# A mixture of experts in a two-block network: experts by pairs on rounded weights, or by fours in plain float32 on column tiles

**Profiler page.** One profiled execution on the slowest core, in us unless ns is written; L12 is line 12 of the kernel. 1 busy time (PEld: TensorE's weight loads), 2 busy tenths in 40 slices (PEclk: granted clock), 3 DMA queues, 4 the chain that ended last, 5 costly groups with the idle time before them and its releaser, 6 DMA issues.

```text
span 2295.8 us, 30238 instructions
## 1 busy us (share of the span) xinstructions
PE 2063.4 (90%) x12316; PEld 1830.9 (80%) x12316; DVE 1258.2 (55%) x1555; ACT 1195.2 (52%) x1555; POOL 678.8 (30%) x362
## 2 busy tenths in 40 slices
PE   6976899899989999699988898999899887998997
PEld 6855777777777777599986787999899876888997
DVE  3554677667666676544459533444444477534443
ACT  4443567666666666544454444444544454444443
POOL 1201455645564464212213120222122122111221
PEclk9987899999999999899999899999999999999999
DMA  7412587777777787645542343445455533433551
GB/s 220 152 37 74 189 302 281 274 281 286 271 262 291 275 293 283 240 160 172 191 162 93 133 162 109 166 166 195 143 198 180 170 110 95 163 130 127 185 200 47
DMA packets 252332, 428.55 MB, mean 187 GB/s; under 512 B 10000, under 2 KB 136096, under 8 KB 252192
## 3 DMA queue, kind: packets, MB, share of 16 engines
q1 hardware_dynamic: 246304, 420.50, 52.7%
q10 hardware_dynamic: 5888, 6.08, 0.9%
HBM read 425.51 MB, written 1.05 MB: 186 GB/s over the span
## 4 chain that ended last, share of the span: by engine, by line
PE 75%; DVE 9%; POOL 9%; ACT 4%; issue 2%; ACTq 0%; DMA 0%; DVEq 0%
PE bank L437 22%; PE bank L438 21%; PE bank L439 21%; POOL chunk_lo L424 4%; PE bank L495 3%; PE bank L1221 3%; POOL scratch L1557 2%; PE bank L1276 2%; POOL w_small_lo L1550 1%; POOL w_small_hi L1550 1%; ACT chunk_hi L406 1%; DVE chunk_lo L415 1%; PE bank L768 1%; ACT gate_tok L464 1%; PE bank L1998 1%
## 5 line engine op out<-in xcount | busy, mean ns | idle before, releaser
L406 ACT ACTIVATE chunk_hi<-weights 128x1024 fp32r<-128x1024 f32 x800 | 839.1, 1058 | 440.4 <-PE bank L439 440.3
L415 DVE TENSOR_TENSOR chunk_lo<-weights,chunk_hi 128x1024 fp32r<-128x1024 f32 x600 | 792.8, 1337 | 451.4 <-ACT chunk_hi L406 449.5
L424 POOL TENSOR_TENSOR chunk_lo<-weights,chunk_hi 128x1024 fp32r<-128x1024 f32 x200 | 524.3, 2624 | 1456.0 <-ACT chunk_hi L406 1456.0
L437 PE MATMUL bank<-normed_T_hi,chunk_hi 128*128 128x256 f32 x1824 | 517.7, 284 | 1.4 <-DVE chunk_lo L415 1.4
L438 PE MATMUL bank<-normed_T_lo,chunk_hi 128*128 128x256 f32 x1824 | 516.8, 283 | 0.0
L439 PE MATMUL bank<-normed_T_hi,chunk_lo 128*128 128x256 f32 x1824 | 516.8, 283 | 0.0
L437 PE MATMUL bank<-chunk_hi,normed_T_hi 128*128 128x512 f32 x944 | 379.1, 402 | 63.7 <-POOL chunk_lo L424 43.0
L439 PE MATMUL bank<-chunk_hi,normed_T_lo 128*128 128x512 f32 x944 | 372.3, 394 | 0.0
L438 PE MATMUL bank<-chunk_lo,normed_T_hi 128*128 128x512 f32 x944 | 372.3, 394 | 0.0
L437 PEld LDWEIGHTS bank<-normed_T_hi,chunk_hi 128*128 128x128 f32 x1824 | 350.5, 192 | 5.5 <-DVE chunk_lo L415 1.5
L438 PEld LDWEIGHTS bank<-normed_T_lo,chunk_hi 128*128 128x128 f32 x1824 | 350.6, 192 | 3.2
(11 more groups left out here) (286 smaller groups left out, 2099.5 us busy)
## 6 DMA issues: line engine op xcount, KB each, us to landing
weights<-in_expert_w SPq DMA_DIRECT2D x192, 1024.0 KB, 5.9
weights<-in_ffn_w SPq DMA_DIRECT2D x132, 1024.0 KB, 5.2
weights<-in_w_in SPq DMA_DIRECT2D x32, 1024.0 KB, 5.2
weights<-in_xa_wkv SPq DMA_DIRECT2D x16, 1024.0 KB, 5.4
weights<-in_w_out SPq DMA_DIRECT2D x12, 1024.0 KB, 5.1
weights<-in_xa_wq SPq DMA_DIRECT2D x8, 1024.0 KB, 5.3
weights<-in_xa_wo SPq DMA_DIRECT2D x8, 1024.0 KB, 5.0
k_T<-in_mem ACTq DMA_DIRECT2D x2, 1024.0 KB, 4.8
```

Of the source, the lines that this page charges most:

```text
L406: e.activation(hi, source, ACT.Copy).then_inc(*rounded(n))
L415: e.tensor_tensor(lo, source, hi.bitcast(F32), ALU.subtract).then_inc(*rest_dve(n))
L424: e.tensor_tensor(lo, source, hi.bitcast(F32), ALU.subtract).then_inc(*rest_pool(n))
L437: e.matmul(out_ap, lhs.hi, rhs.hi, start=first, stop=False)
```

**Old kernel.**

| What | us |
|---|---|
| Median of three runs (2306.13 to 2307.17) | 2307.1 |
| The profiled execution's own time | 2297.99 |
| Its span, first to last instruction | 2295.8 |

**Task.**

```python
g_idx = argmax(x @ w_grp + b_grp)                  # one of 4 groups per token
e_logits = (x @ w_exp + b_exp)[the 8 experts of g_idx]
top_v, top_i = top_k(e_logits, 2)
gate = softmax(top_v) * g_prob
# each expert e, over the tokens that chose it:
hb = silu(xb @ w1[e]) * (xb @ w3[e])               # 1024 -> 512, twice
y = hb @ w2[e]                                     # 512 -> 1024
out[token] += gate * y
```

**Modification.** The expert weights leave the stream of units. Experts are worked on in eight groups of four, with 32 slots each, so that the four experts' slots make 128. Expert c of a group uses columns 32c to 32c+31 of TensorE's array: its 32 slots are the stationary operand, its weights stream past as plain float32, and its result lands on partitions 32c to 32c+31 of a bank that the four share. There is no rounding and no split of these weights. A unit is still 1 MB, but half of a weight is now cut so that a partition holds rows that follow each other in memory: one piece of 8 KB, where a partition had four pieces of 2 KB (w1, w3) or two of 4 KB (w2) before. The inputs and hidden values are dealt to partitions by the same turns (`k:D:DT`, `f:D_EXPERT:D_EXPERT // P`). Units land in 15 places of 1 MB: the six ring slots, the five chunk buffers, and `q_T`, `v_tok` and the two halves of `mix_T`. VectorE writes the one-hot matrices (four instructions a group), the first of them before the plan of extra blocks, which moves behind the first up-products. GpSimd has no work between the second norm and the end of the experts. The stream of units no longer runs ahead over the border into or out of the experts, but is begun again behind them (`act_split`, `dve_split`, `pool_split`).

```diff
-SLOTS = 64
+SLOTS = 32
+GROUP = P // SLOTS
+GROUPS = N_EXPERTS // GROUP
...
+def expert_parts(w):
+    tiles = w.rearrange("(p t) n -> p t n", p=P)
+    half = w.shape[0] // P // 2
+    return [tiles[:, h * half:(h + 1) * half, :] for h in range(2)]
...
+        expert_rooms = ([x[:, :] for x in ring] + [plain[:, :] for _, plain in chunk_rooms]
+                        + [flat(q_T[:, :, :]), flat(v_tok[:, :, :])] + [plain[:, :] for _, plain in mix_rooms])
...
+        expert_units = [(group, m, half, c, expert_parts(a[w][0][group * GROUP + c])[half])
+                        for group in range(GROUPS) for m, w in enumerate(("expert_w1", "expert_w3", "expert_w2"))
+                        for half in range(2) for c in range(GROUP)]
+        room_of = [(i - len(expert_units)) % N_ROOMS for i in range(len(expert_units))]
...
+                            done = e.matmul(b[:, k % 4 * P:(k % 4 + 1) * P], work[:, t, k:D:DT],
+                                            hots[group % 2][:, t * P:(t + 1) * P], start=(t == 0), stop=(t == TT - 1))
...
+            def up(group, m, half):
...
+                rooms = weights(group, m, half)
+                for j in range(4):
+                    k = 4 * half + j
+                    for c in range(GROUP):
+                        done = e.matmul(b[slots(c), :], x_group[group % 2][:, k, slots(c)],
+                                        rooms[c][:, j * 512:(j + 1) * 512], start=(k == 0), stop=(k == DT - 1))
+                done.then_inc(*pe_done(("experts", group, m, half)))
...
+                for j in range(2):
+                    f = 2 * half + j
+                    for column in range(2):
+                        for c in range(GROUP):
+                            done = e.matmul(bank(("down", group, column))[slots(c), :],
+                                            hidden_T[:, f * P:(f + 1) * P][:, slots(c)],
+                                            rooms[c][:, j * D + column * 512:j * D + (column + 1) * 512],
+                                            start=(f == 0), stop=(f == D_EXPERT // P - 1))
...
+            gather(0)
+            for group in range(GROUPS):
+                up(group, 0, 0)
+                if group == 0:
+                    extra_begun()
+                    extra_turned()
+                else:
+                    scatter(group - 1)
+                up(group, 0, 1)
+                if group == 0:
+                    extra_plan()
+                turn_gated(group)
+                up(group, 1, 0)
+                if group + 1 < GROUPS:
+                    gather(group + 1)
+                up(group, 1, 1)
+                turn_hidden(group)
+                down(group, 0)
+                down(group, 1)
+            scatter(GROUPS - 1)
...
+        def sp_experts(e):
...
+            for room, (group, m, half, _, source) in zip(room_of, expert_units):
+                for f in freed[room]:
+                    e.wait_ge(*f)
+                freed[room] = [pe_done.of(("experts", group, m, half))]
+                e.dma_start(expert_rooms[room].rearrange("p (a b) -> p a b", a=source.shape[1]), source).then_inc(
+                    expert_loaded[room], 16)
```

More of the change, by code:

```diff
@@ L1131, in build @@
         place = plan[:, 0:2 * N_EXPERTS].rearrange("p (t e) -> p t e", t=TT)
-        by_expert = plan[0:N_EXPERTS, 64:128]
+        by_expert = plan[0:N_EXPERTS, 64:72]
         count, more, above, start = (by_expert[:, i:i + 1] for i in range(4))
[L1134 to L1137, removed]
@@ L1167, in skip @@
[L1167 to L1168 removed]
+        owns, shift, below = (plan[0:N_EXPERTS, 72 + 16 * i:72 + 16 * i + EXTRA] for i in range(3))
+        shifts = plan[:, 128:128 + EXTRA]
+        both_T = gain_row[0:N_EXPERTS, 0:2 * T]
+        x_group = [scratch[2 + i][:, 0:DT * P].rearrange("p (k s) -> p k s", s=P) for i in range(2)]
+        silu_group, hidden_group = scratch[0][:, 0:512], scratch[0][:, 512:1024]
+        hidden_T = scratch[1][:, 512:1024]
+        result = gain_row
+        hots, gateds, backs = ([flat(attn[:, :, :])[:, 512 * i + T * j:512 * i + T * (j + 1)] for j in range(2)]
+                               for i in range(3))
@@ L1211, in gather, with extra_begun, extra_turned @@
-            def gather(pair):
+            def extra_begun():
+                b = pe_bank(e, "begun")
+                e.wait_ge(*dve_done.of("more"))
+                e.matmul(b[0:N_EXPERTS, 0:1], before_me[0:N_EXPERTS, 0:N_EXPERTS], more, start=True, stop=True).then_inc(
+                    *pe_done("begun"))
+            def extra_turned():
+                b = pe_bank(e, "both_T")
+                for t in range(TT):
+                    e.transpose(b[0:N_EXPERTS, t * P:(t + 1) * P], place[:, t, :], ident)
+                for t in range(TT):
+                    done = e.transpose(b[0:N_EXPERTS, T + t * P:T + (t + 1) * P], gates[:, t, :], ident)
+                done.then_inc(*pe_done("both_T"))
@@ L1272, in scatter @@
-                e.wait_ge(*dve_done.of(("result", pair)))
+                e.wait_ge(*act_done.of(("back", group)))
+                e.wait_ge(*act_done.of(("result", group, 0)))
+                e.wait_ge(*dve_done.of(("result", group, 1)))
                 for t in range(TT):
-                    for half in range(2):
-                        for i, r in enumerate((result_split.hi, result_split.lo)):
-                            done = e.matmul(banks[2 * t + half][:, :], back_split[pair % 2][:, t * P:(t + 1) * P],
-                                            r[:, half * 512:(half + 1) * 512], start=(pair == 0 and i == 0),
-                                            stop=(pair == PAIRS - 1 and i == 1), skip_group_check=True)
@@ L1279, in scatter @@
-                done.then_inc(*pe_done(("scatter", pair)))
-            pair_steps(skip, gather, up, scatter, turn_hot, down, turn_hidden)
+                    for column in range(2):
+                        done = e.matmul(banks[2 * t + column][:, :], backs[group % 2][:, t * P:(t + 1) * P],
+                                        result[:, column * 512:(column + 1) * 512], start=(group == 0),
+                                        stop=(group == GROUPS - 1), skip_group_check=True)
+                done.then_inc(*pe_done(("scatter", group)))
```

452 lines of the change are left out of this document (199 added, 253 removed).

**Estimate beforehand.** Loads, hidden before, were taken to become the bound: 177 units x 2.53 = 448 us after 243, residual done at 705 instead of 960.84, 1.8 lost behind; net −254.0, profiled 2044.0, plus 9.1 gives 2053 us, range 2028 to 2150.

**Outcome.** New time over old: 0.883, so faster.

The change takes 2038.7 us (median of four runs, 2030.7 to 2039.9), against 2306.6 us for the kernel before beside it: a ratio of 0.883, 95% interval 0.881 to 0.886. The forecast was 2053 us, with a range of 2028 to 2150. The profiled execution took 2030.7 us, its span is 2028.9, so in the profiles the gain is 2295.8 − 2028.9 = 266.9 us, where 254.0 were forecast.

A forecast was written before the change was run, and what follows sets the result against it.

The forecast's parts named there:

- The bound: Expert stretch: loads, 60.7 us a group against TensorE's 31 to 52, become the bound from an overlap of 1.8 upwards.
- rival without overlap: Expert products: column tiles do not overlap, TensorE needs 749 us, total 2337 us, slower than before; chance 0.06.
- rival at an overlap of 1.5: Expert products: column tiles overlap only 1.5 times, TensorE needs 85 + 443 = 528 us, total about 2116 us.
- The rest of a group: TensorE per group beside expert products: gather 3.5, scatter 3.5, transposes 0.7, uncovered wait 3; together 10.6 us.
- range of the partial overlaps: Rival for expert products: partial overlap of 1.2 to 1.8, or places that run dry, 2080 to 2250 us; partial overlap's chance 0.10.
- step 1: Start of expert loads: first unit enters ring slot 3 at 192.5 us; all 15 places full at 230.5.
- Step 3: First block of 16 products takes 10.4 us, four places free at 243; then 177 units take 448 us, landed at 693.
- step 2: Before the first expert product: slot_of at 224.0, one-hot matrix 0.5 us, gather 6.9, DVE and semaphores 1; product at 232.6.
- rival of a clock that stays at 1.2 GHz: Expert stretch: TensorE's times double, total 2070 us with four side by side, 2402 with two; chance with two 0.05.
- The loads' price: Expert units of 1 MB in 8 KB pieces: 415 GB/s, 2.53 us each; rival of 2.7 to 2.93 us, chance 0.10.
- Behind the experts: After the residual: DVE's three rests before the norm while ACT squares two tiles, 1.8 us lost.

The follow-up runs named there:

- e4: The change with the second half of each expert matrix left out, 96 units loaded instead of 192, same products: 1870.8 us (one run).
- e3: The change with every expert product issued twice into the same sum, same loads: 2053.6 us, ratio to the kernel before 0.891.
- e8: The change with each expert product over the whole array width, one after another, instead of in 32-row column tiles: 2347.4 us (one run).
- e2: The change with a block's products ordered one column tile after another instead of dealt over the four by turns: 2081.1 us (one run).
- after_again: The changed kernel unaltered, run once more beside the follow-up runs on the same chip: 2039.3 us, ratio to the kernel before 0.885.
- e7: The change with 11 places for units instead of 15: 2048.3 us, ratio to the kernel before 0.891.
- e6: The change with three more 1 MB places and columns put side by side by the copies that write them: 2029.0 us, ratio to the kernel before 0.881.
- e5: The change with 8 KB pieces kept but columns put side by side by the copies that write them: 2027.5 us, ratio to the kernel before 0.882.

**Why the prediction was right, point by point.**

| step | forecast | measured |
|---|---|---|
| first expert unit issued | 192.5 | 178.7 |
| all places full | 230.5 | 220.0 |
| first expert product | 232.6 | 230.9 |
| loads go on | 243 | 234.6 |
| 177 units, landing included | 450 us, to 693 | 446.3 us, to 681.0 |
| last block to residual | 12 us, to 705 | 12.8 us, to 693.8 |
| lost behind it | 1.8 us | 0.1 us |

- **The bound** was named rightly: loads from an overlap of 1.8 upwards. e4 and e3 show it from both sides. It was one mechanism with its turning point, and the runs stand on both sides of it. The rival without overlap was worked out at 2337 us, and e8 took 2347.4. The rival at an overlap of 1.5 was worked out at 528 us for TensorE, and e2, with 1.55 in a block, took 523.6; that these are so close is luck in part. The rest of a group was taken too small (next point), and blocks in a row cost less than 8.9 us each: (523.6 − 8 x 16) / 48 = 8.2. In time the two differ more, 2116 against 2081.1 us. The range of the partial overlaps (1.2 to 1.8, 2080 to 2250 us) does not follow from the prediction's own sum, which gives 2226 us at 1.2 and, at 1.8, no more than the forecast's 2053.
- **The rest of a group** was taken at 10.6 us and is about 16 (e4). Most of the difference is the gather, 3.5 us taken and 7.9 measured (L1236). In the change it lies under the loads and costs nothing; in e8 it shows: 48 blocks of 13.7 us and 8 times 16 are its 785 us.
- **Start, step 1, was misread** by 14 us. I took GpSimd's rest at 190.11 for that of the last w_out chunk. The kernel before rounds four chunks ahead, so that was an expert chunk's; the last w_out rest is the one before it:

```profile
176.79 2.44 POOL L424 TENSOR_TENSOR chunk_lo<-weights,chunk_hi 128x1024 fp32r<-128x1024 f32 x1 [52.13 <-ACT chunk_hi L406]
```

  It ends at 179.2, and in the new trace slot 3 is loaded at 178.7. The error cost nothing, since the places were full before the first block both in the forecast (230.5 against 232.6, 2 us to spare) and in the run (220.0 against 230.9).
- **Step 3's block was mis-sized**, and that is 6.7 of the 12.9 us by which the forecast was off: 10.4 us taken for the first block, 3.7 measured (230.9 to 234.6). With the 1.7 us of step 2 the loads went on 8.4 us earlier than 243. The block runs at 2.4 GHz already (starts 0.43 us apart) and at an overlap of four, not in between two and four: the granted clock was 0.50 up to 227 us and 1.00 from 228 on, while the gather still ran. In `after_again` it was 0.67 from 240 to 245 us and the block took 5.3 us, so the full clock there is not sure in every run. The rival of a clock that stays at 1.2 GHz falls with it: over the stretch the clock is 0.85.
- **Step 2** had two errors of opposite sign: the gather started 2.3 us sooner than taken (222.2 against 224.0 and 0.5 for the one-hot matrix), but from its start to the first expert product there were 8.7 us, not 7.9, since its records are 0.240 us apart, where 0.216 was taken (twice 0.108; below). The terms of the step add up to 232.4 and not 232.6; with that slip the product came 1.7 us early.
- **The loads' price** was right: 2.53 us taken, 446.3 / 177 = 2.52 measured over the whole, 2.49 where nothing disturbs them. The Trainium skill's 358 GB/s ("DMA: Bandwidth & Descriptors", Where 436 GB/s comes from) is not the bound here: the trace holds 421 GB/s for 350 us, on one core with nothing beside it. The Trainium skill's "Perfetto Trace Analysis", Roofline, allows a core alone up to some 435 GB/s, and with that the trace agrees.
- **Behind the experts** 0.1 us was lost, not 1.8: DVE's three rests end at 693.74 + 4.01 = 697.75, ACT's squares and its table load at 697.90, so the two run side by side to almost the same point. The forecast had left the table load out of ACT's side: 1.28 us behind the squares, before the change as well.
- **Sum:** 8.4 us from the restart, 3.7 from the loads and 1.7 behind, less 0.8 in the last block, are 13.0 us; the profiles differ from the forecast by 12.9. The median lies 8.0 us above the profiled run, 9.1 were taken.

**What to carry to other kernels.**

When the work that hides the loads goes away, cost the loads next: their price for the new piece, and how many are in before the first use, decide the rest. Here four column tiles ran at a time in plain float32 when neighbouring instructions went to different tiles; with one tile's products in a row the overlap fell from four to 1.55 (e2). Where loads are the bound, look for what stops them at the start: a place that is free early was worth a little less than one unit (7 to 9 us for four places in e7, 6.3 for three in e6), while quicker products under the loads were worth nothing (e5).

**What the runs showed of the hardware that was not expected.**

- A stationary operand whose 128 columns lie eight elements apart takes 0.238 us a record in the gather at either clock level (0.240 in the first group at a granted clock of 0.50, 0.238 in the others); side by side it is 0.213 at 0.50 and 0.112 at 1.00. The weight load itself reads 335 ns against 192. Putting the columns in order costs on the engine that writes them: ACT's copy of 1024 columns went from 1.15 to 2.16 us, DVE's product of 512 from 0.69 to 1.05.
- A product that waits for its busy column tile does not hold up the next tile's: in e2's block shown above that one begins when the tile before has started its third product of four.
- A unit of 1 MB costs 2.72 us in pieces of 2 KB, 2.57 in 4 KB, 2.49 in 8 KB.
